# The mixer's half-empty stack packed over both partition halves, and another split of the inverse's batches

## The diff under test

The seventh stack's chunk is now held for the first channel tile on the lower partitions and for the second tile on the upper ones, so that it has 2 matrices in each half instead of 4 in one. The buffers of the inverse are indexed by matrix (26 in a half instead of 28), and the batches become 3 and 4 stacks, 12 and 14 matrices. The seventh stack is turned by a product with the identity instead of a transpose, its outputs get a slot of their own, and the selection of outputs takes it with an added product per tile and source.

```diff
-BATCHES = ((0, 1, 2, 3), (4, 5, 6))
+BATCHES = ((0, 1, 2), (3, 4, 5, 6))
+LAST = NS - 1
+N_MAT = UNITS * (NS - 1) + UNITS // 2
...
+def matrices_of(s):
+
+    if s == LAST:
+        return tuple((2 * s, p, h, p, h) for h in range(2) for p in range(PAIRS))
+    return tuple((c, p, h, c % 2, 2 * h + p) for p in range(PAIRS) for h in range(2) for c in (2 * s, 2 * s + 1))
...
+        batch = lambda b: slice(UNITS * BATCHES[b][0], min(UNITS * (BATCHES[b][-1] + 1), N_MAT))
+        count = lambda b: batch(b).stop - batch(b).start
...
 def turn_pe(pe, i, s):
-                    last = pe.transpose(bank[0:rows, k // 2, (k % 2) * W + p * P:(k % 2) * W + (p + 1) * P], of, ident[:])
+                    at = (k % 2) * W + pair_at(s, p) * P
+                    if s == LAST:
+                        last = pe.matmul(bank[half(p), k // 2, at:at + P], of, ident[:], start=True, stop=True)
+                    else:
+                        last = pe.transpose(bank[:, k // 2, at:at + P], of, ident[:])
...
 def products_pe(pe, i, s):
+            for c, p, h, f, q in matrices_of(s):
+                t0 = pair_at(s, p) * TOK
+                pe.matmul(bank[half(f), 2 + h, t0:t0 + TOK], k_t[half(h), p, cols(c)], a_t[half(h), p, cols(c)], start=True, stop=True)
...
 def inverse_pe(pe, i, prep):
-                        for q in range(UNITS):
-                            for f in range(len(chunks_of(s))):
-                                at = ((s % 4) * UNITS + q) * TOK
-                                last = pe.matmul(pair_of(level, 0, b)[half(f), at:at + TOK], m_l[half(f), b, s % 4, q, :],
-                                                 x[half(f), s, q, :], start=True, stop=True)
+                        for u in range(UNITS * s, UNITS * s + units_of(s)):
+                            at = (u - batch(b).start) * TOK
+                            for f in range(2):
+                                last = pe.matmul(pair_of(level, 0, b)[half(f), at:at + TOK], m_l[half(f), u, :], x[half(f), u, :],
+                                                 start=True, stop=True)
...
 def select_pe(pe, i):
-                    pe.matmul(SEL_BANK[:, t0:t0 + OWN_S], of[:, SLOT_OWN], sel_own[:], start=True, stop=True)
+                    pe.matmul(SEL_BANK[:, t0:t0 + OWN_S], of[:, SLOT_A], sel_own[:], start=True, stop=False)
+                    pe.matmul(SEL_BANK[:, t0:t0 + OWN_S], src[:, SLOT_C, 0:P], sel_c[:, p, :], start=False, stop=True)
...
 def inverse_act(act, i, prep):
-                    act.activation(t_sb[:, batch_stacks(b)].rearrange("p s q t -> p (s q t)"), in_pair(level, 0, b), ACT.Copy
+                    act.activation(t_sb[:, batch(b)].rearrange("p u t -> p (u t)"), in_pair(level, 0, b), ACT.Copy
...
 def inverse_dve(dve, i, prep):
-                    done, at = 2 * (level - 1) + b, batch_stacks(b)
-                    flat = lambda t: t[:, at].rearrange("p s q t -> p (s q t)")
+                    done, at = 2 * (level - 1) + b, batch(b)
+                    flat = lambda t: t[:, at].rearrange("p u t -> p (u t)")
                     dve.wait_ge(add_out, 10 * i + done + 1)
                     dve.tensor_tensor(flat(xt), flat(xt), in_pair(level, 1, b), ALU.add).then_inc(xt_ready, 1)
...
 def inverse_pool(pool, i, prep):
-                    pool.tensor_tensor(m_l[:, b, 0:n], m[:, batch_stacks(b)],
-                                       masks[:, level, None, None, :].to_broadcast((P, n, UNITS, TOK)), ALU.mult).then_inc(ml_done, 1)
+                    pool.tensor_tensor(m_l[:, batch(b)], m[:, batch(b)], masks[:, level, None, :].to_broadcast((P, count(b), TOK)), ALU.mult
+                                       ).then_inc(ml_done, 1)
```

More of the change, by code:

```diff
@@ L550, in in_pair @@
         def in_pair(level, product, b):
-            n = len(BATCHES[b]) * W
-            return pair_of(level, product, b)[:, 0:n]
+            return pair_of(level, product, b)[:, 0:count(b) * TOK]
         def decay_low_pe(pe, i, n):
@@ L565, in decay_low_pe @@
             for s in W_STACKS[n]:
-                rows = stack_rows(s)
-                place = aux[0:rows, s % 4 // 2, (s % 2) * W:(s % 2 + 1) * W].rearrange("p (a n) -> p a n", a=PAIRS)
+                if s == LAST:
+                    for d in range(2):
+                        for p in range(PAIRS):
+                            last = pe.matmul(aux[half(p), 1, 0:P], low[:, 0, d, s * P:s * P + TOK], up[:, p, d, :],
+                                             start=(d == 0), stop=(d == 1))
+                    continue
+                place = aux[:, s % 4 // 2, (s % 2) * W:(s % 2 + 1) * W].rearrange("p (a n) -> p a n", a=PAIRS)
                 for d in DIRS_OF[s]:
-                    last = pe.matmul(place, low[:, 0, d, s * P:s * P + rows], up[:, :, d, :],
+                    last = pe.matmul(place, low[:, 0, d, s * P:(s + 1) * P], up[:, :, d, :],
                                      start=(d == DIRS_OF[s][0]), stop=(d == DIRS_OF[s][-1]))
@@ L593, in cumulate_pe @@
                 for c in chunks_of(s):
-                    f = c % 2
-                    last = pe.matmul(aux[:, f, (s % 4) * P:(s % 4 + 1) * P], sg[half(f), s, p * P:(p + 1) * P], lm[half(f), :],
+                    f, a = (p, 0) if s == LAST else (c % 2, p)
+                    last = pe.matmul(aux[:, f, (s % 4) * P:(s % 4 + 1) * P], sg[half(f), s, a * P:(a + 1) * P], lm[half(f), :],
                                      start=True, stop=True)
@@ L613, in turn_pe @@
                     pe.wait_ge(g_in, NS * i)
-            rows = stack_rows(s)
+            rows = TOK if s == LAST else P
             for k, src in enumerate((b_t, k_t, kv, a_t)):
-                if s == NS - 1 and k < K_V:
+                if s == LAST and k < K_V:
                     continue
@@ L632, in products_pe @@
                 pe.wait_ge(o_in, 2 * i)
[L633 to L637, removed]
-                                  start=True, stop=True)
[L639 to L651, removed]
+            for c, p, h, f, q in matrices_of(s):
+                t0 = pair_at(s, p) * TOK
+                pe.matmul(bank[half(f), 2 + h, t0:t0 + TOK], k_t[half(h), p, cols(c)], a_t[half(h), p, cols(c)], start=True, stop=True)
+            for n, left in enumerate((b_t, k_t)):
+                for c, p, h, f, q in matrices_of(s):
+                    if c in OUT_SLOT:
+                        t0 = (1 + n) * P + pair_at(s, p) * TOK
+                        pe.matmul(bank[half(f), 2 + h, t0:t0 + TOK], left[half(h), p, cols(c)], r_t[half(h), i % 2, p, out_cols(c)],
+                                  start=True, stop=True)
+            for c, p, h, f, q in matrices_of(s):
+                t0 = pair_at(s, p) * TOK
+                last = pe.matmul(bank[half(f), 4 + h, t0:t0 + TOK], b_t[half(h), p, cols(c)], a_t[half(h), p, cols(c)],
+                                 start=True, stop=True)
             last.then_inc(b_out, 1)
@@ L662, in first_w_pe @@
             for s in (2 * n, 2 * n + 1):
[L663 to L668, removed]
+                for c, p, h, f, q in matrices_of(s) if s < NS else ():
+                    at = (s % 2) * W + unit_in(s, p, h).start
+                    last = pe.matmul(bank[half(f), 4 + n % 2, at:at + HEAD], ka[half(f), UNITS * s + q, :],
+                                     tok[half(f), s, K_V, unit_in(s, p, h)], start=True, stop=True)
             last.then_inc(w_out, 1)
@@ L704, in inverse_pe @@
                     for s in stacks:
[L705 to L708, removed]
+                        for u in range(UNITS * s, UNITS * s + units_of(s)):
+                            at = (u - batch(b).start) * TOK
+                            for f in range(2):
+                                last = pe.matmul(pair_of(level, 1, b)[half(f), at:at + TOK], t_sb[half(f), u, :], xt[half(f), u, :],
                                                  start=True, stop=True)
@@ L721, in solve_pe @@
                 pe.wait_ge(g_in, NS * i + s - 1)
[L722 to L727, removed]
+            for c, p, h, f, q in matrices_of(s):
+                place = bank[half(f), s % 2, :].rearrange("p (k n) -> p k n", k=2)[:, :, unit_in(s, p, h)]
+                last = pe.matmul(place, xt[half(f), UNITS * s + q, :], tok[half(f), s, K_A:K_W + 1, unit_in(s, p, h)],
+                                 start=True, stop=True)
             last.then_inc(g_out, 1)
@@ L743, in carry_pe @@
             tk = lambda f, k, p, h: tok[half(f), s, k, unit(p, h)]
-            for p in range(PAIRS):
+            for p in range(PAIRS) if s < LAST else ():
                 for x_, h_ in ((0, 0), (1, 1), (0, 1), (1, 0)):
@@ L758, in carry_pe @@
             for c, n in WITH_READ:
[L759 to L765, removed]
@@ L766, in carry_pe @@
-            for p, h in PH if pair else ():
-                for n, kind in ((0, K_W), (1, K_V)):
[L768 to L772, removed]
+                for chunk, p, h, f, q in matrices_of(s) if c // 2 == s else ():
+                    if chunk == c:
```

(79 more changed lines are left out.)

78 lines of the change are left out of this document (44 added, 34 removed).

## The computation

```python
def step(S, inp):
    r_t, w_t, k_t, v_t, a_t, b_t = inp
    sa = jnp.einsum('bhvk,bhk->bhv', S, a_t)
    S = S * w_t[:, :, None, :] + sa[..., None] * b_t[:, :, None, :] + v_t[..., None] * k_t[:, :, None, :]
    return S, jnp.einsum('bhvk,bhk->bhv', S, r_t)
...
outs.append(o)
bonus.append(jnp.sum(rh * kd * r_k, axis=-1, keepdims=True) * vh)
o = (outs[0] + outs[1]).astype(jnp.float32)
```

## Baseline

| | before |
|---|---|
| time, median of 3 runs (range) | 2999.62 us (2902.44 to 3007.3) |
| profiled execution, its own time | 2884.0 us |
| its span, slowest core | 2882.2 us |
| spans of the 8 cores | 2858.3 to 2882.2 us |
| TensorE busy | 2409.1 us (84%) |
| VectorE busy | 1419.1 us (49%) |
| ScalarE busy | 611.8 us (21%) |
| GpSimd busy | 421.8 us (15%) |

### One profiled run, no edit

The page is one execution under the profiler, slowest core; times in us unless marked ns, Lnnn a source line. Parts: engine busy times, 40 slices in busy tenths (PEclk is TensorE's granted clock), DMA queues, the critical chain, the costliest instruction groups (busy, mean ns, idle before and its releaser), DMA issues. The chain is left out here.

```text
span 2882.2 us, 61125 instructions; the slowest of 8 cores (2858.3 to 2882.2 us)
## 1 busy us (share of the span) xinstructions
PE 2409.1 (84%) x27494; PEld 2018.9 (70%) x27494; DVE 1419.1 (49%) x2417; ACT 611.8 (21%) x1028; POOL 421.8 (15%) x369
## 2 busy tenths in 40 slices
PE   5228999999883998998998995899798749999997
PEld 2118999999882788887887885899798734444443
DVE  6751677777633465565556563210021664444443
ACT  0031122122332434444434431000000100000001
POOL 0000000000001423422422430000000013323231
PEclk9669999999996999999999997999899879999998
DMA  9612676676552110010011002668768539999995
GB/s 316 215 55 91 249 248 240 241 253 240 200 177 84 38 45 29 18 45 29 19 45 32 16 8 89 212 235 296 271 206 273 190 117 341 342 336 338 337 340 193
DMA packets 105508, 507.92 MB, mean 176 GB/s; under 512 B 21024, under 2 KB 30496, under 8 KB 57376
## 3 DMA queue, kind: packets, MB, share of 16 engines
q1 hardware_dynamic: 74720, 317.75, 32.5%
q0 software_dynamic: 23040, 167.78, 17.0%
q10 hardware_dynamic: 7488, 18.48, 1.7%
HBM read 482.47 MB, written 21.50 MB: 175 GB/s over the span
## 5 line engine op out<-in xcount | busy, mean ns | idle before, releaser
L130 PE MATMUL kvr_ps<-h_hi,kvr_w_hi 128*128 128x320 f32 (+1 forms) x1280 | 309.2, 307 | 34.2 <-DVE kvr_w_lo L119 33.2
L2016 DVE CUSTOM_DVE_ANT_0 e_prod<-e_u,e_h_ps 128x1024 f32<-128x1024 f32 x160 | 195.4, 1221 | 280.1 <-DMA e_u<-in_u_tab,e_ids 265.8
L130 PE MATMUL kvr_ps<-h_lo,kvr_w_hi 128*128 128x320 f32 (+1 forms) x1280 | 306.5, 304 | 0.0
L130 PE MATMUL kvr_ps<-h_hi,kvr_w_lo 128*128 128x320 f32 (+1 forms) x1280 | 306.4, 304 | 0.0
L142 DVE CUSTOM_DVE_ANT_0 kvr_prod<-kvr_ada,cond_rows 128x2048 f32<-128x2048 f32 x128 | 292.8, 2288 | 2.2
L1947 PE MATMUL e_o_ps<-e_v,e_act 128*80 128x512 f32 x640 | 287.9, 593 | 1.2 <-DVE e_act L2007 1.2
L130 PEld LDWEIGHTS kvr_ps<-h_hi,kvr_w_hi 128*128 128x128 f32 x1280 | 222.5, 191 | 41.5 <-issue 24.6
L1080 POOL TENSOR_TENSOR r_m_l<-r_m,r_masks 128x1024 f32<-128x1024 f32 x80 | 173.4, 2169 | 471.4 <-ACT r_m L876 259.3
L130 PEld LDWEIGHTS kvr_ps<-h_hi,kvr_w_lo 128*128 128x128 f32 x1280 | 223.4, 191 | 0.0
L130 PEld LDWEIGHTS kvr_ps<-h_lo,kvr_w_hi 128*128 128x128 f32 x1280 | 223.2, 191 | 0.0
L119 DVE TENSOR_TENSOR kvr_w_lo<-kvr_w_raw,kvr_w_hi 128x1024 fp32r<-128x1024 f32 x96 | 117.4, 1223 | 188.8 <-ACT kvr_w_hi L115 188.8
(11 more groups left out here) (318 smaller groups left out, 4010.7 us busy)
## 6 DMA issues: line engine op xcount, KB each, us to landing
own_w<-in_w_own SPq DMA_DIRECT2D x114, 1024.0 KB, 5.6
kvr_ada<-in_w_ada_rows SPq DMA_DIRECT2D x64, 1024.0 KB, 6.5
kvr_w_raw<-in_w_kvr SPq DMA_DIRECT2D x96, 512.0 KB, 7.1
m_rows<-in_w_ada_rows SPq DMA_DIRECT2D x20, 1024.0 KB, 18.9
s_kv<-kvr_out ACTq DMA_DIRECT2D x32, 416.0 KB, 2.4
r_kv<-s_kv SPq DMA_DIRECT2D x32, 416.0 KB, 4.3
m_ada<-in_w_ada_early SPq DMA_DIRECT2D x12, 1024.0 KB, 20.6
x_in<-in_x SPq DMA_DIRECT2D x16, 320.0 KB, 8.0
```

Of the source, the lines that this page charges most:

```text
L130: last = pe.matmul(out[:, bank, 0:t1 - t0], w, x[:, slot * UK + k, t0:t1], start=(slot == 0 and k == 0 and n == 0), stop=(slot == 1 and k ...
L2016: dve.tensor_tensor_reduce(prod[:], u[:, t % SLOTS, half * HALF_D:(half + 1) * HALF_D], h_ps[:, half, :], 1.0, 0.0, ALU.mult, ALU.add, sco ...
```

## On the chip

New time over old: 0.9881, so faster.

The changed kernel is faster by 1.2%: the ratio of its time to that of the kernel before is 0.9881, with a 95% interval of 0.9855 to 0.9907. Four runs of it took 2860.81 to 2933.25 us (median 2867.39), four of the kernel before 2898.10 to 3007.30 us (median 2951.03). Both medians hold executions in which a part of the chip ran at a lower clock; the ratio leaves those out.

What follows compares the result with a forecast made beforehand. TensorE was taken to bound the inverse's first three levels, VectorE's queue the last two. Gains of 1.6 and 1.7 us, the rest cancelling, made 3.3 us in 8 groups, 26 us: likeliest 2974 us, range 2866 to 2994.

Steps and rivals of the forecast that it cites:

- The forecast of the sum: Whole kernel: all gains less give-backs make 3.3 us in each of 8 groups, 26 us, under one per cent.
- The likeliest time: Whole kernel: 2974 us, with a chance of 0.89 of landing within 2% of the time before.
- counter-case of 3010 us: Lone products' gain vanishes behind VectorE's queue; selection and turn lengthen the stretch between inverses by 1.2 us a group.
- The term of the lone products: Inverse, first three levels: four lone products become two pairs, 0.27 us less per product step, 1.6 us a group over six.
- the sentence that TensorE bounds three levels: Inverse, first three levels: TensorE bounds the kernel, preparation fills gaps between products, and rows follow without a wait.
- the prediction's own row: Inverse, last levels: cited profile rows with TensorE waits of 3.28, 0.92 and 1.81 us, each to end 0.3 to 0.6 earlier.
- The term of the smaller first batch: Inverse, last two levels: 1024 to 768 columns shortens VectorE's addition and transpose, 64 records become 48; 1.7 us a group.
- The stretch outside the inverse: Packed stack saves about 1 us a group on TensorE; four selection products, 0.2 us each, and the turn give it back.
- The turn by a product, which was feared: Packed stack turned by a full float32 product: with the added selection products, gives back about 1 us a group.

## Afterwards

### Why the prediction came near in its sum and failed in its time and its parts

**The main cause.** The change did two things: it packed the seventh stack's chunk over both partition halves, and it moved the boundary between the two batches from 4 and 3 stacks to 3 and 4. The time comes mostly from the boundary, and not from the packing that gave the change its name. With the boundary moved alone a group fell by 2.67 us of the 3.24 us, and the kernel was at 0.9936 of the time before (interval 0.9911 to 0.9962), with 3.9 us for zeroing PSUM in it that only this kernel needed. Levels 3 and 4 gave 1.79 us of the 2.67 and the serial chain 1.17, while level 5 took 0.41 back. With the packing alone a group was 0.3 to 0.8 us longer and the kernel at 0.9994 (0.9962 to 1.0025). The packing's 0.58 us a group on top (102.50 to 101.92 us) come only once the boundary has moved.

**The forecast of the sum.** Forecast were 3.3 us in each of eight groups, 26 us in all. Measured are 3.24 us in each of the seven groups that have a successor, 22.7 us, and 2.8 us ahead of the first inverse, which the forecast did not have; the mixer fell by 25.8 us in all. The agreement is partly luck, as the terms show: one gain was counted in a level that did not give it, a loss was put at nothing, and a gain of 1.25 us was not seen.

**The likeliest time.** 2974 us was taken as 26 us off 2999.62 us, the median of three runs. That step failed: the changed kernel took 2867.39 us in the median, 107 us less, and most of this is the base and not the gain. The three runs of before spread over 105 us, and the profiled execution of the same kernel had taken 2884.0 us; thirteen later runs of the kernel before had a median of 2896.20 us. From its two lowest times in the result, 2898 and 2902 us, 26 us off are 2872 to 2876. The range, 2866 to 2994 us, was to cover the spread of before, but ended below the base itself and below the prediction's own counter-case of 3010 us; the measured median lies at its lower end.

**The term of the lone products** was 1.6 us a group: four products that ran alone become two pairs, 0.27 us less in each of six product steps, two in each of the first three levels, since TensorE was said to bound these. The price was nearly right: both batches together take 3.25 us instead of 3.47, so 0.22 us, and level 2, with two such steps, falls by 0.46 us. The step that failed is the sentence that TensorE bounds three levels. It bounds two. The third ends with VectorE's addition and transpose, and the prediction's own row, with 3.28 us of waiting at the start of level 4, said so. With the packing alone levels 1 and 2 fell by 0.66 and 0.46 us, and the third by 0.11 us only.

**The term of the smaller first batch** was 1.7 us in the last two levels, from fewer columns in VectorE's addition and transpose and shorter products. Its mechanism was right, but its place was not: the wait at the start of level 4 belongs to level 3, which ends with it, and levels 3 and 4 together fall by 2.54 us, while level 5 grows by 0.16 us. The wait ahead of the solve, which was to end 0.3 to 0.6 us earlier, fell from 1.71 to 1.57 us in the mean. With the boundary alone levels 3 and 4 give 0.93 and 0.86 us, and level 5 takes 0.41 back. For level 3 a sum can be read off the timeline: the first batch's product is about 0.5 us shorter ahead of ScalarE's work on the norms, and VectorE's addition and transpose behind it are 0.27 us shorter each, 1.0 us against 0.93 measured.

**The stretch outside the inverse** was counted as zero: about 1 us gained on the packed stack's products, and about as much given back by the added products of the selection and by the turn of the packed stack. The gain was 0.51 us, in the outputs; in the chain, where VectorE and TensorE take turns, packing alone gained at most 0.3 us. The give-back was larger: the selection grew by 1.38 us in the mean, the first W by 0.35 and the bonus by 0.27, so that outputs, first W, selection and bonus together lost 1.49 us. The selection's four added products stand 0.22 us apart, 0.89 us, which is the median's growth; the mean's rest comes with a lower granted clock in that stretch, 0.92 instead of 0.99. What lengthened first W and bonus is open. The turn by a product, which was feared, costs 0.03 us: its second source follows the first by 0.27 us, 0.24 before.

**What was missed** is 1.25 us a group in the chain. GpSimd's first mask used to start when the fourth stack was there, and held VectorE's update of the chain's state for 1.42 us instead of 0.28. With three stacks in the first batch it starts earlier and falls into a stretch in which VectorE waits for TensorE. Splitting that mask in the kernel before brought the chain from 18.78 to 17.75 us, though the group fell by 0.36 us only; delaying it in the changed kernel brought the chain from 17.53 to 17.96 us and the group from 101.92 to 102.43.

**Open.** With the packing alone, solve and carry took 0.9 to 1.0 us more, and that hides its gain. They ran at a granted clock of 0.91 in the mean, against 0.96 before and 1.00 in the changed kernel and with the boundary alone. The wait of TensorE for VectorE ahead of the solve was 1.98 us there, 1.71 before, 1.57 in the changed kernel. In the kernel before, the 19 of 56 carries at 0.89 to 0.90 followed waits of 1.81 us in the mean and took 15.41 us; the 37 others followed waits of 1.66 us and took 14.03. With the packing alone 46 and 47 of 56 were at the lower clock, which by these prices is about 0.7 us a group (an estimate); but its carries at full clock were longer too, 14.7 to 14.9 us, and why is not known. No run changed the wait by itself.

### What to carry to other kernels

When work is split into batches that pass through several engines, move the boundary by itself first: what the first batch costs on the engine that ends the wait can decide more than the work saved. Before a level is called bound by an engine, read what ends the wait at its end, not the unbroken row in its middle. Where a serial chain of small VectorE steps runs, look at which GpSimd instruction starts beside it: the moment at which GpSimd is let go can cost more than its work.

### What the runs showed of the hardware

In nearly all places of these traces a VectorE instruction with two operands in SBUF waits for a GpSimd `tensor_tensor` that started before it. VectorE's update of the chain's state reads the buffers z and from_b in SBUF and ended within 0.1 us of GpSimd's mask each time (1.42 us beside a mask of 2.37 us, 0.89 beside 1.84, 0.28 alone). The step just ahead of it, which reads PSUM and SBUF, took 0.29 us beside the same mask, as it does without it. The Trainium skill, "SBUF — State Buffer", section "SBUF: two separate sides", says that the two engines share a pair of ports as an exclusive lock, held for a whole instruction, against VectorE instructions with two SBUF inputs. By that rule the update would wait for the mask's end, and the trace agrees: delayed to the fourth stack, a mask shorter by 0.53 us held it 0.53 us less.

The same shows in the preparation of the next group, in larger pieces. First GpSimd's mask and VectorE's product r_b_t in the kernel before, core 0, then the same product in the changed kernel, core 4:

```profile
1325.86 2.38 POOL L1080 TENSOR_TENSOR r_m_l<-r_m,r_masks 128x768 f32<-128x768 f32 x1 [0.23 <-PE r_bank L694]
...
1326.47 2.65 DVE L931 SCALAR_TENSOR_TENSOR r_b_t<-r_b_t,r_em 128x832 f32<-128x832 f32 x1
...
1310.89 1.02 DVE L956 SCALAR_TENSOR_TENSOR r_b_t<-r_b_t,r_em 128x832 f32<-128x832 f32 x1
```

In all 112 places before, this product followed a GpSimd instruction and took 2.63 to 2.77 us; in the changed kernel it took 1.02 us in the 19 places where none had started before it. It stands on VectorE's queue ahead of the additions of the fourth and fifth level, so GpSimd may lengthen TensorE's waits there too. What that costs was not tried. The traces hold a few places that went the other way: in the kernel before, on each core, the first group's second mask began 0.49 us ahead of VectorE's `r_xt<-r_m,r_masks`, and VectorE took its usual 1.2 us while the mask took 3.4 us instead of 1.8.

A 64x64 float32 product alone in its half of the array took about as long as two in different halves (0.13 us, and 0.13 us a pair). The Trainium skill, "TensorEngine Tiling (Array Packing)", section "Key Properties", says that tiles operate independently; the trace agrees, since 104 records took 3.47 us with four lone products and 3.25 us with none.

A granted clock of 1.00 is TensorE's upper level, 2.4 GHz; a mean of 0.89 is a stretch that ran partly at the lower one, 1.2 GHz. The windows of two carries on one core of the kernel before (length, busy times by engine, then the granted clock, the DMA share and GB/s) show what it is worth there:

```profile
1019.86:1035.30 15.44, 15.22 (x480) 15.08 (x481) 8.04 (x20) 4.77 (x8) 0.00 (x0) 0.89 0.19 53
1235.01:1248.41 13.40, 13.40 (x480) 13.33 (x481) 8.04 (x20) 4.77 (x8) 0.00 (x0) 1.00 0.21 63
```

The same 20 VectorE instructions and 480 records take 15.44 us at 0.89 and 13.40 us at full clock; over all 56 carries the means are 15.41 and 14.03 us. Of the 56 carries, 19 were at 0.89 to 0.90 before the change; in the changed kernel the lowest stands at 0.99.
